# SwiGLU feed-forward of an fp32 decoder trunk: gate and up by columns, 256 at a time, with the weight pieces stationary

## The diff under test

The first 512 columns of gate and of up stay as they were. The other 2304 go in 9 steps of 256 columns. In a step the weight piece of 128x128 is stationary: its high part meets the input's high and low parts, which now lie side by side as one moving operand of 512 columns (`xhl`), and its low part meets the high part alone, 256 columns. A unit of gate or up is then 8 matmuls of 512 columns and 8 of 256. The two halves of a PSUM bank are partial sums, which VectorE adds with a reduction (`gate_sum`, and the first line of `hidden`); gate and up have columns on the partitions, and their product is used for the down projection as it is. A feed-forward still has 66 units with the same bytes; steps 1 to 9 load their gate and up pieces as 4 chunks of 256 columns.

```diff
-NJ = FF // BLK
+SUB = 256
+NJ = (FF - BLK) // SUB
...
+def ffn_base(j):
+
+    return 8 * j if j < 2 else 6 * j + 4 - 2 * (j == NJ)
+
+
+def h_slot(j):
+
+    return 2 * ((j + 1) % 3) if j else 0
...
-        xh = sb("xh", [P, D // P, NT, P], F32R)
-        xl = sb("xl", [P, D // P, NT, P], F32R)
+        xhl = sb("xhl", [P, D // P, 2, NT, P], F32R)
+        xh, xl = xhl[:, :, 0], xhl[:, :, 1]
...
+        gs, us, hs = (arena[:, (2 * NT + n) * BLK:(2 * NT + n + 1) * BLK].rearrange("p (c n) -> p c n", c=2) for n in range(3))
...
 # SyncE: loads
-                def block_of(j):
+                for col in (0, FF):
                     for k in range(0, 8, 2):
-                        load(win, k, j * BLK, BLK)
-                        if i == 0 and j == 0 and k == 2:
+                        load(win, k, col, BLK)
+                        if i == 0 and col == 0 and k == 2:
                             load_x(1)
-                    if j:
-                        for k in range(2):
-                            for c in range(2):
-                                load(wout, j * 4 - 4 + 2 * k, c * BLK, BLK)
-                    for k in range(0, 8, 2):
-                        load(win, k, j * BLK + FF, BLK)
-                block_of(0)
                 if i == 0:
                     sp.dma_start(consts[:, P:CONST["sink"][0]], A["consts"][:, P:]).then_inc(c_landed, 16)
                     sp.dma_start(const("sink"), A["swa_sinks"][0].partition_broadcast(P)).then_inc(p_landed, 16)
                 norm_load(i)
...
+
+                def down(*chunks):
+                    for c in range(2):
+                        for k in chunks:
+                            load(wout, k, c * BLK, BLK)
+                for j in range(1, NJ + 1):
+                    for col in (0, FF):
+                        for k in (0, 4):
+                            load(win, k, BLK + (j - 1) * SUB + col, SUB)
+                    if j == 1:
+                        down(0), down(2)
+                    elif j < NJ - 1:
+                        down(2 * j)
+                down(2 * NJ - 2)
+                down(2 * NJ, 2 * NJ + 2)
...
 # ScalarE
+            def hidden_hi(i, j):
+
+                act.wait_ge(h_done.sem, h_done.at(i, j))
+                act.activation(hth[:, h_slot(j):h_slot(j) + 2].rearrange("p c t m -> p c (t m)"), hs, ACT.Copy).then_inc(th_done.sem, 1)
+
+            def silu(i, j):
+
+                if j:
+                    act.wait_ge(gs_done.sem, gs_done.at(i, j))
+                    ins = act.activation(gs, gs, ACT.Silu)
+                else:
+                    act.wait_ge(w_used, ends["gate", i, 0])
+                    for t in range(NT):
+                        ins = act.activation(sg[:, t], ps[:, t, :], ACT.Silu)
                 ins.then_inc(silu_done.sem, 1)
...
 # VectorE
+            def hidden_lo(i, j):
                 dve.wait_ge(th_done.sem, th_done.at("h", i, j))
+                at = slice(h_slot(j), h_slot(j) + 2)
+                dve.tensor_tensor(htl[:, at].rearrange("p c t m -> p c (t m)"), hs, hth[:, at].rearrange("p c t m -> p c (t m)").bitcast(F32),
+                                  ALU.subtract).then_inc(tl_done.sem, 1)
+
+            def gate_sum(i, j):
+
+                dve.wait_ge(w_used, ends["gate", i, j])
+                dve.tensor_reduce(gs, ps[:, 0:2, :].rearrange("p c (r n) -> p c n r", r=2), AX.X, ALU.add).then_inc(gs_done.sem, 1)
+
+            def hidden(i, j):
+
                 dve.wait_ge(w_used, ends["up", i, j])
-                for t in range(NT):
-                    up = ps[:, 2 + t, 0:n] if n == BLK else ps[:, t, n:2 * n]
-                    ins = dve.scalar_tensor_tensor(hb[:, t, 0:n], sg[:, t, 0:n], 0.5, up, ALU.mult, ALU.mult)
+                if j:
+                    own(dve.tensor_reduce(us, ps[:, 2:4, :].rearrange("p c (r n) -> p c n r", r=2), AX.X, ALU.add))
+                    dve.wait_ge(silu_done.sem, silu_done.at(i, j))
+                    ins = dve.scalar_tensor_tensor(hs, gs, 0.5, us, ALU.mult, ALU.mult)
+                else:
+                    dve.wait_ge(silu_done.sem, silu_done.at(i, 0))
+                    for t in range(NT):
+                        ins = dve.scalar_tensor_tensor(hb[:, t], sg[:, t], 0.5, ps[:, 2 + t, :], ALU.mult, ALU.mult)
                 ins.then_inc(h_done.sem, 1)
...
-                    b = 8 + 12 * (j - 1)
+                hidden(i, 0)
+                to(u0, 14)
+                hidden_t(i)
+                for j in range(1, NJ + 1):
+                    b = ffn_base(j)
+                    to(u0, b + 8)
+                    gate_sum(i, j)
                     to(u0, b + 10)
-                    hidden_t(i, j - 1, 4, 0)
-                    to(u0, b + 17)
-                    hidden(i, j, BLK)
-                to(u0, 64)
...
 # TensorE
-            def hidden_t(i, j, n):
-                pe.wait_ge(h_done.sem, h_done.at(i, j))
+            def hidden_t(i):
+                pe.wait_ge(h_done.sem, h_done.at(i, 0))
                 for t in range(NT):
-                    ins = transposes(hb[:, t, :], n, 2 + t, t)
+                    ins = transposes(hb[:, t, :], 4, 4 + t, t)
                 ins.then_inc(t_ready.sem, 1)
...
-            def gate_and_up(half):
+            def by_column(half, bank):
+
 
                 u = st["u"]
-                st["u"] += 2
-                ready(u + 1)
-                for t in range(NT):
+                st["u"] += 1
+                ready(u)
+                for c in range(2):
                     for k in range(4):
-                        b_h, b_l = (w[:, u % RING:u % RING + 2, k * 256:(k + 1) * 256] for w in (wh, wl))
-                        a_h, a_l = xh[:, 4 * half + k, t, :], xl[:, 4 * half + k, t, :]
-                        pe.matmul(ps[:, t, :], a_h, b_h, start=(half, k) == (0, 0), stop=False)
-                        pe.matmul(ps[:, t, :], a_h, b_l, start=False, stop=False)
-                        ins = pe.matmul(ps[:, t, :], a_l, b_h, start=False, stop=(half, k) == (1, 3))
-                ins.then_inc(w_used, 2)
+                        n = 4 * half + k
+                        w_h, w_l = (view(w, u % RING, SUB)[:, k, c * P:(c + 1) * P] for w in (wh, wl))
+                        x_h, x_hl = (xhl[:, n, 0:r].rearrange("p r t m -> p (r t m)") for r in (1, 2))
+                        if n == 0:
+                            pe.matmul(ps[:, bank + c, :], w_h, x_hl, start=True, stop=False)
+                            pe.matmul(ps[:, bank + c, 0:SUB], w_l, x_h, start=False, stop=False)
+                        else:
+                            pe.matmul(ps[:, bank + c, 0:SUB], w_l, x_h, start=False, stop=False)
+                            ins = pe.matmul(ps[:, bank + c, :], w_h, x_hl, start=False, stop=n == 7)
+                ins.then_inc(w_used, 1)
 
             def ffn(i):
                 run(col_items(0, BLK), True, before=opening(i, 2))
                 run(col_items(2, BLK), False)
-                for j in range(1, NJ):
-                    g = col_items(0, BLK)
-                    pe.wait_ge(silu_done.sem, silu_done.at(i, j - 1))
-                    run(g[0:3], False)
-                    hidden_t(i, j - 1, 4)
-                    run(g[3:4], False)
-                    pe.wait_ge(tl_done.sem, tl_done.at("h", i, j - 1))
-                    run(y_items(4, hth, htl, first=j == 1, last=False), False)
-                    run(col_items(2, BLK), False)
-                wait(pe, silu_done, i, NJ - 1)
-                gate_and_up(0)
-                hidden_t(i, NJ - 1, 4)
-                gate_and_up(1)
-                wait(pe, tl_done, "h", i, NJ - 1)
-                down = y_items(4, hth, htl, first=False, last=False)
-                run(down[0:1], False)
-                hidden_t(i, NJ, 2)
-                run(down[1:2], False)
-                last = y_items(2, hth, htl, chunk0=4, first=False)
-                run([down[2], last[0], down[3], last[1]], True, y=(1, 3),
+
+                def down(j):
+                    pe.wait_ge(tl_done.sem, tl_done.at("h", i, j))
+                    if j == 0:
+                        run(y_items(4, hth, htl, last=False), False)
+                    else:
+                        run(y_items(2, hth, htl, chunk0=h_slot(j), first=False, last=False), False)
+                for j in range(1, NJ + 1):
+                    if j == 1:
+                        pe.wait_ge(silu_done.sem, silu_done.at(i, 0))
+                    else:
+                        pe.wait_ge(gs_done.sem, gs_done.at(i, j - 1))
+                    by_column(0, 0)
+                    if j == 1:
+                        hidden_t(i)
+                    by_column(1, 0)
+                    pe.wait_ge(h_done.sem, h_done.at(i, j - 1))
+                    by_column(0, 2)
+                    by_column(1, 2)
+                    if j < NJ - 1:
+                        down(j - 1)
+                down(NJ - 2)
```

(88 more changed lines are left out.)

## The program it belongs to

```python
def _swiglu(x, w_in, w_out):              # x 256x1024, w_in 1024x5632, w_out 2816x1024
    gate, up = jnp.split(x @ w_in, 2, axis=-1)
    return (jax.nn.silu(gate) * up) @ w_out
for i in range(DEPTH):
    x = _layernorm(a * x + 0.5 * _swiglu(x, ffn1_w_in[i], ffn1_w_out[i]), ln_g[i, 0], ln_b[i, 0])
    ...                                   # mixer of layer i, layernorm
    x = _layernorm(a * x + 0.5 * _swiglu(x, ffn2_w_in[i], ffn2_w_out[i]), ln_g[i, 2], ln_b[i, 2])
    x = x + jax.nn.sigmoid(x @ ple_w_gate[i]) * (p[i] @ ple_w_proj[i])
```

## The kernel as it stood

| | before |
|---|---|
| median of 3 runs | 2264.76 us (2262.39 to 2268.1) |
| profiled execution, own time | 2263.29 us |
| its span | 2261.4 us |
| TensorE matmul busy | 2225.7 us, 98% |
| VectorE busy | 1328.7 us, 59% |
| ScalarE busy | 1084.7 us, 48% |
| DMA queue q1 | 399.76 MB in 212816 packets, 54% of 16 engines' span |
| chain that ended last | PE 89%, DVE 5%, ACT 2%, DMA 2% |
| mean granted TensorE clock | 0.998 of full speed |

### Profiler output for the unedited kernel

The page is one execution under the profiler, slowest core; times in us unless marked ns, Lnnn a source line. Parts: engine busy times, 40 slices in busy tenths (PEclk is TensorE's granted clock), DMA queues, the critical chain, the costliest instruction groups (busy, mean ns, idle before and its releaser), DMA issues.

```text
span 2261.4 us, 26415 instructions
## 1 busy us (share of the span) xinstructions
PE 2225.7 (98%) x10756; PEld 1825.0 (81%) x10756; DVE 1328.7 (59%) x1658; ACT 1084.7 (48%) x1340; POOL 18.1 (1%) x53
## 2 busy tenths in 40 slices
PE   8999999999999899999999999999999999999999
PEld 6888878888888678888888878878887888888887
DVE  5446575456545864556556766765556545666545
ACT  5444564445444654445444453454445444565433
POOL 0000000000000000000000000000000000000000
PEclk9999999999999999999999999999999999999999
DMA  8564546555654356547564544536565654546553
GB/s 290 185 189 149 173 134 207 189 187 186 209 182 149 131 175 204 177 145 235 178 207 137 184 141 136 189 113 222 177 195 173 214 189 155 168 149 204 176 187 109
DMA packets 212937, 401.45 MB, mean 178 GB/s; under 512 B 12368, under 2 KB 30928, under 8 KB 212688
## 3 DMA queue, kind: packets, MB, share of 16 engines
q1 hardware_dynamic: 212816, 399.76, 54.0%
HBM read 398.66 MB, written 1.05 MB: 177 GB/s over the span
## 4 chain that ended last, share of the span: by engine, by line
PE 89%; DVE 5%; ACT 2%; DMA 2%; issue 1%; POOL 0%; SPq 0%; ACTq 0%; DVEq 0%; POOLq 0%
PE ps L1102 26%; PE ps L1103 25%; PE ps L1104 25%; PE ps L1145 4%; DVE wl L771 2%; PE ps L1210 1%; PE ps L1209 1%; PE ps L1208 1%; ACT wh L499 1%; DMA raw<-in_ffn_w_in 1%; DMA raw<-in_ple_w_gate 1%; PE ps L1326 1%; PE ps L1429 1%; PE ps L1345 1%; DMA raw<-in_swa_w_out 0%
## 5 line engine op out<-in xcount | busy, mean ns | idle before, releaser
L771 DVE TENSOR_TENSOR wl<-raw,wh 128x1024 fp32r<-128x1024 f32 x730 | 867.1, 1222 | 479.8 <-ACT wh L499 475.1
L499 ACT ACTIVATE wh<-raw 128x1024 fp32r<-128x1024 f32 x730 | 752.6, 1058 | 595.1 <-PE ps L1104 416.0
L1102 PE MATMUL ps<-wh,xh 128*128 128x512 f32 x2064 | 813.0, 394 | 4.7 <-DVE xl L778 4.7
L1104 PE MATMUL ps<-wh,xl 128*128 128x512 f32 x2064 | 803.5, 389 | 0.0
L1103 PE MATMUL ps<-wl,xh 128*128 128x512 f32 x2064 | 803.2, 389 | 0.0
L1102 PEld LDWEIGHTS ps<-wh,xh 128*128 128x128 f32 x2064 | 388.7, 188 | 86.1 <-DVE xl L778 6.4
L1104 PEld LDWEIGHTS ps<-wh,xl 128*128 128x128 f32 x2064 | 388.3, 188 | 81.3
L1103 PEld LDWEIGHTS ps<-wl,xh 128*128 128x128 f32 x2064 | 388.8, 188 | 76.6
L1102 PE MATMUL ps<-wh,hth 128*128 128x512 f32 x736 | 289.1, 393 | 2.0 <-DVE htl L784 2.0
L1104 PE MATMUL ps<-wh,htl 128*128 128x512 f32 x736 | 286.8, 390 | 0.0
L1103 PE MATMUL ps<-wl,hth 128*128 128x512 f32 x736 | 286.5, 389 | 0.0
(11 more groups left out here) (109 smaller groups left out, 1118.4 us busy)
## 6 DMA issues: line engine op xcount, KB each, us to landing
raw<-in_ffn_w_in SPq DMA_DIRECT2D x352, 512.0 KB, 4.7
raw<-in_ffn_w_out SPq DMA_DIRECT2D x176, 512.0 KB, 4.4
raw<-in_dil_w_in SPq DMA_DIRECT2D x72, 512.0 KB, 4.4
raw<-in_sb_w_in SPq DMA_DIRECT2D x48, 512.0 KB, 4.6
raw<-in_ple_w_gate SPq DMA_DIRECT2D x32, 512.0 KB, 4.8
raw<-in_sb_w_out SPq DMA_DIRECT2D x16, 512.0 KB, 5.0
gb<-in_ln_g SPq DMA_DIRECT2D x12, 512.0 KB, 6.0
gb<-in_ln_b SPq DMA_DIRECT2D x12, 512.0 KB, 6.6
```

What stands on the lines that cost most here:

```text
L499: act.activation(wh[:, u % RING, :], raw[:, u % RAWS, :], ACT.Copy).then_inc(hi_done, 1)
L771: dve.tensor_tensor(wl[:, u % RING, :], raw[:, u % RAWS, :], wh[:, u % RING, :].bitcast(F32), ALU.subtract).then_inc(lo_done, 1)
L1102: pe.matmul(out_, a_h, b_h, start=start, stop=False)
L1104: return pe.matmul(out_, a_l, b_h, start=False, stop=stop)
```

## Expected

The prediction took TensorE to bound the kernel: 2264.8 us, minus 32 for removed tile transposes, plus 14 for more, shorter matmuls, gives 2247 us, range 2238 to 2258 us.

## Timing with the edit

The edit hardly moved the run time (-0.3%).

| | before | after |
|---|---|---|
| median of 7 runs each | 2263.31 us | 2258.10 us (2256.63 to 2262.18) |
| ratio, 95% interval | | 0.997 (0.996 to 0.998) |
| profiled span | 2261.4 us | 2254.7 us |
| VectorE busy | 1328.7 us, 59% | 1497.3 us, 66% |
| DMA queue q1, packets and share | 212816, 54.0% | 278352, 55.0% |

The account below looks back on a forecast made before the run.

Parts of the forecast that it names:

- TensorE bounds the feed-forward: TensorE is busy 98% of the span, its feed-forward matmuls follow without a gap, so only what it issues counts.
- The waits elsewhere: Outside the changed gate and up work: down, mixers, embeddings and boundaries keep their work, so no term in the sum.
- The turning: TensorE transposes of tiles in each feed-forward: eight with switches worth 0.88 us, 36 such groups removed, -32 us.
- the price of a pair: Gate and up, one 512-column and one 256-column matmul: 0.3467 us against 0.3407, 8 times 288 units, +14 us.
- The strongest way to slower: VectorE waits and narrower loads stop TensorE half a microsecond in each of 72 steps: +36 us, 2283 us; slower 0.07.
- the ring: Buffer for loads, 8 units deep; in the slower case, loads in pieces half as wide no longer keep it full.
- A step of VectorE: VectorE's work in a step of 6 units (16.5 us): about 11.2 us, a busy share of about 68%, off the path.

## Looking back

### Why the change won 5 us where 18 were forecast

The main cause: the long passes of the new order are dearer than the ones that were measured for the forecast. A matmul of 512 columns in a row of its like costs 227 ns, counted from its start to the next; in the new order, where matmuls of 512 and of 256 columns alternate, it costs 236 ns on average. A pair is one of each, and the change issues 2304 pairs: 812.9 us for them is 352.8 ns a pair, against 346.7 in the forecast and 340.7 for the same columns in three halves of a long pass. The added cost is 2304 x 12.1 ns = 28 us, not 14.

Point by point:

- That TensorE bounds the feed-forward, and that only what it issues counts, was right in the main: after the change it had 0.0 us of idle time before the passes of the 256-column steps. The waits elsewhere, put at no change, became 3.7 us shorter.
- The turning was said to be worth 0.88 us for eight tiles, 32 us in all. With one tile of eight turned (of four in the last block) and the others left out, so that the down projection worked on stale numbers, the kernel before took 2235.1 us instead of 2264.2. That is 29.1 us for 38 of the 44 tiles of each feed-forward, where the starts in the trace promised 33. The mechanism was right, the size within 12%.
- The step that failed is the price of a pair, "0.006 us times 8 pairs times 288 units is +14 us". It added the distance of short passes among short ones to that of long passes among long ones, and the new code has neither. A pair cost 352.8 ns, so this term was +28 us. With the same matmuls in rows of four long (512 columns) and four short (256) the changed kernel took 2252.8 us and a pair 350.7 ns; in rows of sixteen and sixteen 2247.7 us and 348.3 ns. That last is 16.7 us less than the kernel before took in the same series, where 18 were forecast for the same work without a cost of mixing. So the order of the passes, and not their number, decided over 10 of the missing 13 us.
- Other reasons for the dearer pass were tried. The new roles of the operands: with every pass made long, the passes start every 227 ns, so no. Columns just written by the short pass: with the short pass in the other half of its PSUM bank the time was 2259.1 us, so no. One bank for both passes: with nearly every pass in the other bank than the one before it the time was 2253.1 us and a pair 350.3 ns, but in the second unit of gate a pair still took 353.8 ns, and in that of up, the same code, 346.9. So alternating banks is not enough, and whether it has a part is open. Other engines and transfers in the way: the 48 steps of six units all took 352.2 ns a pair within 0.1 ns, at every point of the kernel, which speaks against it. The clock: the granted clock was 0.997 to 0.999 of full speed in every profiled run, so no.
- The strongest way to slower, VectorE and narrower loads letting the ring run dry, did not occur. A step of VectorE is 6 x 1.22 + 2 x 1.22 + 0.69 + 0.68 = 11.1 us, where 11.2 were estimated, and loads of the input weights landed in 4.6 us, 4.7 before.

The sum with the sizes of the traces: -32 us for the turning as its records had it, +28 us for the pairs, -4 us; measured -5.2 us, and 6.7 us between the two profiled spans. Counted by starts over both traces, the tiles no longer turned are 28.0 us. The matmuls on the transposed input, gate and up among them, take 24.3 us more: less than 28, because some that they replace were slow ones behind a turning, whose cost the 32 us held. The down projection takes 0.6 us more. TensorE's idle time fell from 31.0 to 27.3 us, 1.35 us of the difference in the first feed-forward, where a wait of 1.97 us went and one of 0.62 us came. That makes 6.8 us. The direction was right; the time came out 0.1 us above the upper end of the range.

The Trainium skill, page "TensorE: Matmul & The Clock Gate", section "Back-to-back issue gap", says that in a stream of weight loads and matmuls the spacing is set by both kinds of instruction together, pipelined. The traces show that the size of a matmul does not set its spacing alone, as the same 512 columns were spaced 227 ns or 236 ns by the order they stood in; no run here changed the weight loads by themselves, so their part in it is not shown.

What stays open is why. The slow passes behind short ones are seen in every kernel here that mixes lengths, and the records show no wait for them; the weight loads have 188 to 189 ns in either place. Alternating alone does not fix the price either: with the banks alternated, the same unit of code went at about 347 or 354 ns a pair, by what had been issued before it.

### What to carry to other kernels

Price a matmul by the distance of its starts in the order in which the new code issues it: where lengths are mixed, look for a place in the trace where a long pass follows a short one, and read the first five passes behind it, not the steady row later. Here they would have given 232 ns, still 4 ns short of what the alternating order cost, so a run of the order itself is the surer price. If a change leads to passes of two lengths, issue them in long rows of one length: here the order alone was worth 10 us of 2258, with the same matmuls. And work taken off a saturated TensorE is worth nearly its full time (29 us of the 33 that the starts of the left-out tiles gave here), so compare it with what the replacement issues, pass by pass.

### What the runs showed of the hardware

- A matmul of 512 columns in fp32r costs 227 ns in a row and 236 ns on average where it alternates with one of 256 columns; after sixteen short ones, or behind the first pass after a turning, five passes are slow before it gets back (232 ns, then 226). One of 256 columns costs 119 ns among its like and, by the records, 117 ns between long ones.
- Matmuls of 512 columns with one stationary operand or the other (input or weight piece) cost the same in a row of their like, 227 ns.
- Alternating matmuls of 512 and 256 columns have more than one steady pace: 351 to 353 ns a pair by unit with both in one PSUM bank, and 354 or 347 ns in the second units of gate and of up of a kernel whose passes nearly all alternate between two banks. The distances repeat within 3 ns from step to step.
- A reduction that adds the two halves of two PSUM banks (128x1024 to 128x512) took VectorE 1.22 us, the same as a subtraction of 1024 numbers in SBUF.
- Twice as many DMA packets for the same bytes in 256 more of the loads (65,536 packets more in all) left the landing time of the input weights as it was (4.6 us after, 4.7 before).
